# Feed-forward weight ring placed 32 bytes further on: 160 bytes from the activations modulo 256 in place of 192

**Profiler page.** The page is one execution under the profiler, slowest core; times in us unless marked ns, Lnnn a source line. Parts: engine busy times, 40 slices in busy tenths (PEclk is TensorE's granted clock), DMA queues, the critical chain, the costliest instruction groups (busy, mean ns, idle before and its releaser), DMA issues. The chain is left out here.

```text
span 3352.5 us, 50692 instructions
## 1 busy us (share of the span) xinstructions
PE 2982.3 (89%) x21350; PEld 2438.8 (73%) x21350; DVE 1669.5 (50%) x1988; ACT 1203.8 (36%) x1818; POOL 371.4 (11%) x255
## 2 busy tenths in 40 slices
PE   6997676977775999999878999999999999799999
PEld 4995572332224998787677998799988876689997
DVE  3227642111116883435355884487533457538853
ACT  4116410000005553425324553455434444425532
POOL 2981001000001000100020000100000007200000
PEclk8998888999996999999899999999999999899999
DMA  6533157999984433131004333143312220223322
GB/s 230 184 98 152 42 198 319 427 426 427 426 374 142 126 101 113 51 101 41 1 15 126 102 101 123 41 139 101 125 64 76 88 77 2 82 82 103 126 95 76
DMA packets 221540, 479.66 MB, mean 143 GB/s; under 512 B 17825, under 2 KB 180092, under 8 KB 207758
## 3 DMA queue, kind: packets, MB, share of 16 engines
q1 hardware_dynamic: 214250, 458.96, 37.9%
q0 software_dynamic: 6912, 16.79, 1.3%
q10 hardware_dynamic: 164, 0.84, 0.1%
HBM read 457.65 MB, written 27.28 MB: 145 GB/s over the span
## 5 line engine op out<-in xcount | busy, mean ns | idle before, releaser
L453 PE MATMUL psum_banks<-u_high,f_ffn_ring 128*128 128x256 f32 (+1 forms) x1408 | 406.5, 289 | 0.9 <-DVE f_ffn_ring L3178 0.9
L454 PE MATMUL psum_banks<-u_low,f_ffn_ring 128*128 128x256 f32 (+1 forms) x1408 | 405.6, 288 | 0.0
L455 PE MATMUL psum_banks<-u_high,f_ffn_ring 128*128 128x256 f32 (+1 forms) x1408 | 405.5, 288 | 0.0
L2106 PE MATMUL psum_banks<-expert_ring,experts_x_t 128*64 128x512 f32 x1024 | 232.6, 609 | 65.0 <-DMA expert_ring<-in_expert_w_gate 32.7
L453 PEld LDWEIGHTS psum_banks<-u_high,f_ffn_ring 128*128 128x128 f32 x1408 | 264.6, 188 | 10.1 <-DVE f_ffn_ring L3178 4.3
L455 PEld LDWEIGHTS psum_banks<-u_high,f_ffn_ring 128*128 128x128 f32 x1408 | 265.7, 189 | 5.9
L454 PEld LDWEIGHTS psum_banks<-u_low,f_ffn_ring 128*128 128x128 f32 x1408 | 264.5, 188 | 6.0 <-issue 0.2
L453 PE MATMUL psum_banks<-f_ffn_sums,f_ffn_ring 128*128 128x256 f32 x960 | 266.1, 277 | 0.3 <-issue 0.3
L454 PE MATMUL psum_banks<-f_ffn_sums,f_ffn_ring 128*128 128x256 f32 x960 | 266.0, 277 | 0.0
L455 PE MATMUL psum_banks<-f_ffn_sums,f_ffn_ring 128*128 128x256 f32 x960 | 266.0, 277 | 0.0
L3164 DVE TENSOR_TENSOR f_ffn_ring<-f_ffn_more,f_ffn_ring 128x2048 fp32r<-128x2048 f32 x44 | 100.9, 2293 | 292.5 <-ACT f_ffn_ring L3058 292.5
(11 more groups left out here) (703 smaller groups left out, 7674.0 us busy)
## 6 DMA issues: line engine op xcount, KB each, us to landing
expert_ring<-in_expert_w_gate SPq DMA_DIRECT2D x32, 2048.0 KB, 37.0
expert_ring<-in_expert_w_up SPq DMA_DIRECT2D x30, 2048.0 KB, 37.3
expert_ring<-in_expert_w_down SPq DMA_DIRECT2D x28, 2048.0 KB, 37.2
f_ffn_more<-in_ffn_w_down SPq DMA_DIRECT2D x88, 512.0 KB, 4.3
weight_pieces<-in_ffn_w_gate SPq DMA_DIRECT2D x48, 512.0 KB, 4.9
weight_pieces<-in_ffn_w_up SPq DMA_DIRECT2D x48, 512.0 KB, 6.8
f_ffn_more<-in_ffn_w_gate SPq DMA_DIRECT2D x40, 512.0 KB, 4.9
f_ffn_more<-in_ffn_w_up SPq DMA_DIRECT2D x40, 512.0 KB, 6.9
```

Source lines behind the costliest of these rows:

```text
L453: nc.tensor.matmul(out, lhs.high, rhs.high, start=start, stop=False, skip_group_check=True)
L454: nc.tensor.matmul(out, lhs.high, rhs.low, start=False, stop=False, skip_group_check=True)
L455: return nc.tensor.matmul(out, lhs.low, rhs.high, start=False, stop=stop, skip_group_check=True)
L2106: last = nc.tensor.matmul(k.ps[half, bank, :], self.xt[:, q, half], self.rows_of(n, a, q * HID, HID), start=q == 0, stop=q == KD - 1)
```

**Old kernel.**

| stage | stationary, start modulo 256 | moving, start modulo 256 | moving minus stationary | columns |
|---|---|---|---|---|
| f0 to f3, plain | ring 32 | u 224 | 192 | 512 |
| f0 to f3, slots | ring 32 | u, sums 224 | 192 | 256 |
| f0 to f3, down | ring or spare 32 | ring 32 | 0 | 512 |
| mix_in, by tokens | h_t 224 | weights 160 | 192 | 256 |
| proj_out, even_out | tokens 224 | weights 160 | 192 | 256 |
| odd_out | tokens 32 | weights 224 | 192 | 256 |
| odd_in, by tokens | u 224 | weights 160 | 192 | 256 |
| odd_in, by features | weights 160 | u 224 | 64 | 512 |
| even_qkvz, by tokens | u 224 | weights 224 | 0 | 256 |
| even_qkvz, by features | weights 224 | u 224 | 0 | 512 |
| ssd_in | weights 64 | u 224 | 160 | 512 |

**Reference program.**

```
for layer in range(2):
    f = swiglu(rmsnorm(h, nw[0]), w_gate[layer,0], w_up[layer,0], w_down[layer,0])
    h = h + 0.5 * rmsnorm(f, nw[1])
    m = even_mixer(...) if layer == 0 else odd_mixer(...)
    h = h + rmsnorm(m, nw[3])
    f = swiglu(rmsnorm(h, nw[4]), w_gate[layer,1], w_up[layer,1], w_down[layer,1])
    h = h + 0.5 * rmsnorm(f, nw[5])
```

**Change tried.** One padding tensor ahead of the ring grows from 64 to 96 bytes per partition.

```
     with Stage(nc, name) as s:
-        s.sb("before_ring", [P, 16])
+        s.sb("before_ring", [P, 24])
         ring = s.sb("ring", [P, H.RING, 2, H.COLS], F32R)
         sums = s.sb("sums", SUMS_SHAPE, F32R, side="right")
```

**Estimate beforehand.** The prediction took the slots to be bound by matmul spacing alone. Slots +23.1 and plain phases +0.4 us, the rest 0, gave 3354.3 + 23.5 = 3377.8, plus 5.0 to the median: about 3383 us, range 3337 to 3400.

**Outcome.** New time over old: 1.0045, so close to no change.

The changed kernel takes 3384.02 us (median of ten runs, 3376.38 to 3391.58), the kernel before 3367.27 us in ten runs beside it (3354.63 to 3377.04). The ratio is 1.0045 with a 95% interval of 1.0026 to 1.0064: slower by some 15 us by the ratio (17 by the two medians), outside what chance explains and just inside the 0.5% that the prediction drew as its bound for "no change". The profiled execution took 3376.38 us against 3354.32 us, 22.1 us more.

A forecast was written before the change was run, and what follows sets the result against it.

The forecast's parts named there:

- What bounds it: Slots of the feed-forward stages: bound by the spacing of successive matmuls and nothing else, 113.4 ns, TensorE without a gap.
- Slots, +23.1 us: 4 x 1680 matmuls, distance 192 to 160: all go to 117.8 ns, 5257 of them losing 4.4 ns each.
- Plain phases, +0.4 us: 4 x 96 matmuls with 512 columns, distance 192 to 160: 1.0 ns more each, ends -2.7 and +2.7 us.
- down phases, VectorE and DMAs, 0: 4 x 528 down-phase matmuls stay at distance 0, ends 14 us either way; work on shifted buffers lies beside TensorE: both 0.
- It doesn't matter at the matmuls: Rival at the slots: distance has no effect, 3359 or 3352 us; chance 0.36, with one or two stages changing rhythm included.
- Faster, by a multiple of 64: Rival: weight reads from a multiple of 64 bytes touch one piece less; slots gain at most 33 us, about 3335 us; chance 0.18.
- Distance 160 like distance 0: Rival at the slots: all matmuls at 120.0 ns, +38 us, 3397 us; chance 0.08.
- The final sum: Whole kernel: 23.1 + 0.4 = 23.5 us more, forecast 3382.8, about 3383 us.
- within 0.5%: Outcome class for the whole kernel: time between 3342.5 and 3376.1 us; chance 0.41.
- slower: Outcome class for the whole kernel: slower by more than 0.5%, above 3376.1 us; chance 0.42.

The follow-up runs named there:

- both_moved: Against the kernel before, activations and sums moved down 32 bytes, rings at distances 192, 160, 224, 0 in f0 to f3: 113.4, 117.3, 118.4, 119.9 ns per matmul.
- kick_32: Kernel before plus an extra 32-column matmul ahead of the first slot of pairs 2, 3 and 4 of each feed-forward stage: 3351.61 us, ratio 0.9963.
- kick_192: Kernel before plus an extra matmul of 8 x p columns ahead of each pair p = 2 to 10, 36 places; windows show 117.6 or 113.2 ns; no total time given.
- kick_once: Kernel before plus one extra 64-column matmul per feed-forward stage, ahead of the first slot of pair 2: 3368.50 us, ratio 0.9994.

**Why the prediction was right, and where not.**

- *What bounds it.* Right: the slots are bound by the spacing of successive matmuls, nothing waits, and only the spacing changed. The page and the busy shares could not have told it.
- *Slots, +23.1 us.* Measured +21.8 in the pair of profiles. But the step "take the next rhythm of 192, 117.8 ns" was right only in size. Distance 160 has rhythms of its own, 117.3 and 118.7 (in f0, f1 and f3 of the profile after 0.5 ns under the value taken, in f2 1.0 above), and never that of 192. The prediction had one 512-column row to choose by, 234.3 against 233.3 ns; that this carried over to 256 columns was luck as much as reasoning, since the order at one length doesn't tell that at the other: distance 0 is tighter than 160 and 192 at 512 columns (226.4 ns against 234.3 and 233.3) and wider than both at 256 (120.0).
- *Plain phases, +0.4 us; down phases, VectorE and DMAs, 0.* Borne out: the plain phases of f1 to f3 are 0.1 us longer each, and each down phase is as long as before to 0.03 us. f0's plain phase is 1.5 us longer, by its start at the half clock.
- *"It doesn't matter at the matmuls".* Wrong, and with it the Trainium skill's rule of two read ports that do not disturb each other ("TensorE: Matmul & The Clock Gate", "Part 2: What happens when you issue a matmul"), as far as it is taken to mean that places cannot matter: 113.4 to 120.0 ns by distance alone. Half of what that rival argued from was right: 276 and 281 ns at one distance are chance.
- *Faster, by a multiple of 64.* Wrong; `both_moved` has both operands at a multiple of 64 (f0, f3) and the activations alone (f1, f2), the changed kernel has the ring alone, and each follows the distance. The price of this case, 33 us, was read wrongly too: it compares the printed 272 ns of a transpose of 128 columns with the 276 ns of 256 columns, and a duration is not a spacing. The closest starts of those transposes are 109 ns apart, for half the columns, so that row bounds nothing. The low end of the range rested on it in part.
- *Distance 160 like distance 0.* Wrong by 1.3 to 2.7 ns.
- *The final sum.* 3383 against 3384.02, which is better than its terms. The forecast was +23.5 us on the first three runs' median, 3359.27. Ten runs of before have 3367.27, and the change costs 15 to 17 us against that and not 23.5. The likely reason is the base: in the two profiles of before three of eight slot phases stand at 117.8 ns for most of their length, and `kick_32`, where all four stand at 113.3 ns from their first kick on, is 12 us faster than before. No run counts the rhythms of the unprofiled ten. The profile before had three of four phases in the faster rhythm, and I added the cost of losing it to all runs. I had written that the spread of before might be rhythm, and should have let it lower the cost by the share of runs that have nothing to lose. By that "within 0.5%" would have been the likeliest class, not "slower": the ratio came to 1.0045.

What stays open: why these distances give these spacings, and why 32 columns turn the stream and 64 do not. No run tells which accesses of weight load and moving stream meet, or whether they do. The values at distances other than 0, 160, 192 and 224 come from one phase each, so a second rhythm there may have been missed.

**What to carry to other kernels.**

Where TensorE is busy without a gap, divide windows by counts and compare the same form of matmul across stages: a few ns in spacing are invisible in busy shares and here were worth 0.5%. Where a weight load stands beside every float32r matmul of 256 columns, place the operands so that moving minus stationary start is 192 modulo 256, the only one of eight distances whose slots ran at 113.4 ns here (mix_in showed it at 64 too; at 512 columns distance 0 was the tighter one, 226.4 ns), and read any run of such a stream as one draw of two: compare windows, or many runs. A small matmul at the head of a phase can set the better draw; its size is to be tried in the stream itself, since 32 columns worked and 64 did not.

**What the runs showed of the hardware that I had not expected.**

- A stream of float32r matmuls of 256 columns with a weight load each has two self-holding rhythms at one and the same place of its operands, 113.3 and 117.8 ns. It held the faster one over the first 1656 of 1680 matmuls with VectorE, ScalarE and DMAs at work beside it, and the same program meets the one or the other from run to run: 7.3 us per phase, in a kernel whose ten runs span 22 us. How much of that span it makes was not measured.
- The way between them is one-sided for kicks: six kicks (three in kick_192, three in kick_32) took a stream from 117.8 to 113.3, and none of the 29 kicks of kick_192 that met the faster rhythm took it back. Slot starts go both ways: in the profile before a late one in f2 took it back, and so did that of the last slot in f0, f1 and f3, a step of 149 ns after which the last 23 matmuls ran at 117.8 ns; in f2 of kick_once a step of 450 ns ahead of the 49th matmul, before its kick, took it from 117.8 to 113.3 ns.
